# The opening of an eight-core Mamba-attention layer kernel: x in five pieces, the first two projection units side by side, the norm's root earlier

## The chip, the cores and the metric

The kernel runs on all eight cores of one Trainium2 chip. Every core takes 64 of the 512 prompt tokens and one of the eight sample tokens, but multiplies the full sequence where the scan and the attention need it. Nothing is exchanged between cores. The metric is the device time in microseconds (us) of the slowest core; lower is better.

## The reference

One layer of a hybrid model, in float32. The normed input is projected once; eight differential-attention heads and sixteen state-space heads read the projection, and their outputs are joined and projected again. A squared-ReLU MLP and a gated per-layer embedding follow. The part that matters here is the beginning:

```
u = _rmsnorm(hp, g_mix[i])                       # u = x * rsqrt(mean(x*x) + eps) * g_mix
q, k, v, z, xbc, dt = _split_proj(u, w_in[i])    # u @ w_in, cut into its parts
...
lam = exp(sum(lambda_q1*lambda_k1)) - exp(sum(lambda_q2*lambda_k2)) + lam_init
...
xs, bm, cm, dtv, a = _ssm_inputs(_causal_conv(xpad, conv_w[i], conv_b[i]), dt, dt_bias[i], a_log[i])
```

x has 2048 features (16 tiles of 128) and, per core, 516 token columns. The division by the norm is done late: the kernel multiplies x times g_mix with the weights and scales the product by `rstd`, the reciprocal root of the mean square of x.

## The kernel before

**Units.** The weights come as 208 units of 1 MB (128 partitions by 2048 numbers), in an order fixed by `UNITS`: X0, X1, Q0, Q1, Q2, Q3, X2, Q4, ... These are units 0, 1, 2 and so on. SyncE's queue loads them into `raw` (four slots while the first stage lasts); the load of a unit waits until the unit that last used the slot has been multiplied (`BEFORE`). For precision each unit is split in two: ScalarE writes the high part `wh` (L523, three slots, `HBEFORE`), VectorE subtracts it from `raw` and leaves the low part `wl` (L806). TensorE multiplies high by high, high by low and low by high. x is split in the same way, tile by tile, into `uhl`: ScalarE L544, VectorE L821.

**Steps.** The array `ORDER` holds steps, and each engine walks them by itself, with semaphores between. Step 0 multiplies X0, step 1 X1, step 2 Q0 and Q1 with the sum of squares of x between them, step 3 Q2 and Q3, step 4 X2. A "full" unit (X, B, K, V) runs `full_hi` (64 matmuls, L1345) and then `full_lo` (32, L1362). An "own" unit (Q, Z, C) has 8 high matmuls (L1387) and 4 low ones (L1391). ScalarE and VectorE emit their splits ahead of the steps by `hi_upto(n)` and `lo_upto(n)`, which mean "all units below n that aren't done yet"; `AHEAD` is 3, 4, 6, 7, 9 for steps 0 to 4. Behind the splits of a step stands its `side(s)`: in step 0 VectorE scales X0's product by `rstd` (L881), ScalarE starts the convolution (L583), VectorE adds three taps (L901); in step 1 ScalarE takes the sigmoid (L602) and VectorE multiplies by it (L908). In step 2 L881 reads X1. X2 uses the PSUM banks of X0, so TensorE waits for X0's L881 before X2.

**The opening.** SyncE issues x in eight pieces of two tiles, with the two halves of unit 0 after the first and the fourth piece, and then whole units. ScalarE splits x and unit 0, issues five small loads (vectors, tables, page numbers, w_dt, p), squares x in four chunks (L556) with the high parts of units 1 and 2 between, and forms the high parts of units 3 to 5. VectorE adds the squares in three additions (L828 once, L833 twice), with low parts between. TensorE sums over the partitions after Q0 (L1328). Then come the small works on ScalarE and VectorE in this order: the split of w_dt (L561, L836) and of p (L563, L838), the lambda products and sums (L842, L844), the exponential of lambda (L565), six small operations of VectorE on lambda (L846 to L852), the root of the mean square (L567) and its reciprocal (L854). A ScalarE function that isn't in the loaded table set gets an ACT_TABLE_LOAD ahead of it.

Of the kernel before, what the change touches and what calls it, by code (L numbers as in the profile page):

```python
# [192 lines left out]
def build(nc, d, d_out):  # L193
    with ExitStack() as ctx:
# [28 lines left out]
        r_own = r_u + (N_SLOTS - N_FIRST) * block_  # L223

        CHUNK = KT * 2 * N * 4
        OWNED = slice(0, OWN + 1)

        def stationary(name, where):
# [112 lines left out]
        def sems(name, n):  # L341
            return [sem(f"{name}{i}") for i in range(n)]
# [9 lines left out]
        act_step, dve_step, pool_step = sem("act_chain"), sem("dve_chain"), sem("pool_chain")  # L352
        q_clear = sem("q_blocks_cleared")

        x_in = sems("x_landed", KT // 2)
        g_in = sem("g_mix_landed")
        tab_in, vec_in, pt_in, wdt_in, p_in, st_in = (sem(n + "_landed") for n in
                                                      ("tables", "vectors", "page_rows", "w_dt", "p", "state"))
# [42 lines left out]
        f_rdy, st_hi, st_lo = (sem(n) for n in ("activations_ready", "activations_hi", "activations_lo"))  # L401
        h_in, h_res, h3_f = sem("own_x_landed"), sem("h_ready"), sem("h3_ready")
        e_cp, e_fin, end_landed = sem("embedding_copied"), sem("e_ready"), sem("last_half_landed")
        start_landed = sem("first_unit_second_half_landed")
        f_sq, h_g, f_y, f_y2 = sem("h3_squared"), sem("h3_gained"), sem("y_ready"), sem("y_ready_pool")
        out_done = sem("outputs_stored")
        k_out_done, v_out_done = sem("k_stored"), sem("v_stored")
# [24 lines left out]

        def halves(w):

            return [slice(0, UNIT)] if 0 < w < len(UNITS) - 1 else [slice(0, UNIT // 2), slice(UNIT // 2, UNIT)]

        def pieces(w, e):

            return w + e + (2 if w > 0 else 1)

        def wait_dead(eng, slot):

# [10 lines left out]
        def bank_pair(f):  # L453
            return 2 * (f % 2)
# [32 lines left out]
        @block.sync  # L487
        def _(sp):
            sp.dma_start(gmix, d["g_mix"]).then_inc(g_in, 16)
            for c in range(KT // 2):  # L490
                sp.dma_start(xt[:, 2 * c:2 * c + 2], d["x"][:, 2 * c:2 * c + 2]).then_inc(x_in[c], 16)
                if c in (0, 3):
                    part_ = halves(0)[c // 3]
                    sp.dma_start(raw[SLOT[0]][:, part_], d["w"][0][:, part_])\
                        .then_inc(start_landed if c else landed[SLOT[0]], 16)
            for w in range(1, len(UNITS)):
                if BEFORE[w] is not None:
                    sp.wait_ge(unit_done, BEFORE[w] + 1)
                elif w >= W_TWO:
                    wait_dead(sp, SLOT[w])  # L500
                for i, part_ in enumerate(halves(w)):
                    sp.dma_start(raw[SLOT[w]][:, part_], d["w"][w][:, part_])\
                        .then_inc(end_landed if i else landed[SLOT[w]], 16)
            sp.wait_ge(f_y2, 1)
            sp.dma_start(d_out["y"][:, Y_DVE:], et[:, Y_DVE:]).then_inc(out_done, 16)
# [3 lines left out]
        def _(act):  # L509
# [4 lines left out]
            def split_hi(w, i):  # L514

                if i == 0:
                    act.wait_ge(landed[SLOT[w]], 16 * LANDING[w])
                elif w:
                    act.wait_ge(end_landed, 16)
                else:  # L520
                    act.wait_ge(start_landed, 16)
                part_ = halves(w)[i]
                A(wh[HSLOT[w]][:, part_], raw[SLOT[w]][:, part_], ACT.Copy).then_inc(hi_done, 1)  # L523

# [13 lines left out]
            act.wait_ge(init, 1)  # L538
            step(A(md[:, 0:1], epsc[:, 0:1], ACT.Copy))
            act.wait_ge(g_in, 16)  # L540
            for c in range(KT // 2):
                act.wait_ge(x_in[c], 16)
                for k in range(2 * c, 2 * c + 2):
                    A(uhl[:, k, 0], xt[:, k], ACT.Copy, scale=gmix[:, k:k + 1]).then_inc(u_hi, 1)  # L544
                if c in (0, 3):
                    split_hi(0, c // 3)
            emitted[0] = 1
            act.dma_start(vec, d["vectors"]).then_inc(vec_in, 16)
            act.dma_start(tab, d["tables"]).then_inc(tab_in, 16)
            act.dma_start(ptab, d["pages"]).then_inc(pt_in, 16)  # L550
# [2 lines left out]
            for c in range(4):  # L553
                if c >= 2:
                    act.wait_ge(x_red, 1)
                A(sqs[c % 2], xt[:, 4 * c:4 * c + 4], ACT.Square).then_inc(x_sq, 1)  # L556
                if c < 2:
                    hi_upto(c + 2)
            hi_upto(AHEAD[2])
            act.wait_ge(wdt_in, 16)  # L560
            A(wdthl[:, :, 0:NSH], wdt, ACT.Copy).then_inc(small_hi, 1)  # L561
            act.wait_ge(p_in, 16)
            A(phl[:, :, 0], pin, ACT.Copy).then_inc(small_hi, 1)  # L563
            act.wait_ge(lam_s, 2)
            A(lams, lams, ACT.Exp).then_inc(lam_e, 1)  # L565
            act.wait_ge(x_sum, 1)
            A(pair(rstd, TH), ps[:, 4:6, 0:TH], ACT.Sqrt, bias=epsc[:, 0:1], scale=1.0 / D_MODEL).then_inc(x_rt, 1)  # L567

            def side(s):

# [226 lines left out]
        def _(dve):  # L797
# [21 lines left out]
            for k in range(KT):  # L819
                dve.wait_ge(u_hi, k + 1)  # L820
                stt(uhl[:, k, 1], xt[:, k], gmix[:, k:k + 1], uhl[:, k, 0].bitcast(F32), ALU.mult, ALU.subtract)\  # L821
                    .then_inc(u_lo, 1)
                if k in (2, 7):
                    split_lo(0, k // 7)
            emitted[0] = 1
            lo_upto(2)
            dve.wait_ge(x_sq, 2)
            tt(part, sqs[0], sqs[1], ALU.add).then_inc(x_red, 1)  # L828
            lo_upto(3)
            for c in range(2, 4):  # L830
                dve.wait_ge(x_sq, c + 1)
                dve.wait_ge(x_red, c - 1)
                tt(part, part, sqs[c % 2], ALU.add).then_inc(x_red, 1)  # L833
            lo_upto(AHEAD[2])
            dve.wait_ge(small_hi, 1)
            tt(wdthl[:, :, NSH:], wdt, wdthl[:, :, 0:NSH].bitcast(F32), ALU.subtract).then_inc(small_lo, 1)  # L836
            dve.wait_ge(small_hi, 2)
# [12 lines left out]
            step(tt(lamp[:, 0, 0:2], T["hcol"], lamv, ALU.mult))  # L850
            step(tt(lamc, lamp[:, 0, 0:1], lamp[:, 0, 1:2], ALU.add))
            step(ts(wsub, V["g_sub"], 1.0 - LAM_INIT, None, ALU.mult))  # L852
            dve.wait_ge(x_rt, 1)
            dve.reciprocal(rstd, rstd).then_inc(x_rc, 1)  # L854
            dve.wait_ge(x_rc, 1)

            def side(s):

# [453 lines left out]
        def _(pe):  # L1312
# [4 lines left out]
            def block_of(w, k, lo):  # L1317
                return part_of(w, lo)[:, k * P:(k + 1) * P]

            LATE = 4  # L1320

            def sum_of_squares():

                pe.wait_ge(init, 1)
# [4 lines left out]
                last.then_inc(x_sum, 1)  # L1329
                pe.wait_ge(tab_in, 16)  # L1330

            def full_hi(u):

                w, f = W[u], FULL[u]
                if f >= 2:
                    wait_read(pe, f - 2)
                pe.wait_ge(hi_done, pieces(w, 0))
                for k in range(KT):
                    if w == 0:
                        if k == KT // 2:  # L1340
                            pe.wait_ge(hi_done, pieces(0, 1))
                        pe.wait_ge(u_lo, k + 1)
                    for part_ in range(2):
                        for i in range(2):
                            mm(ps[:, bank_pair(f) + i, 0:TH], block_of(w, k, False),  # L1345
                               uhl[:, k, part_, i * TH:(i + 1) * TH], start=k == 0 and part_ == 0, stop=False)
                    if w == 0 and k >= LATE:

                        pe.wait_ge(lo_done, pieces(0, 2 * k // KT))
                        for i in range(2):  # L1350
                            mm(ps[:, bank_pair(f) + i, 0:TH], block_of(w, k, True),
                               uhl[:, k, 0, i * TH:(i + 1) * TH], start=False, stop=False)

            def full_lo(u):

                w, f = W[u], FULL[u]
                pe.wait_ge(lo_done, pieces(w, len(halves(w)) - 1))
                for k in range(KT):
                    if w == 0 and k >= LATE:
                        continue  # L1360
                    for i in range(2):
                        last = mm(ps[:, bank_pair(f) + i, 0:TH], block_of(w, k, True),  # L1362
                                  uhl[:, k, 0, i * TH:(i + 1) * TH], start=False, stop=k == (LATE if w == 0 else KT) - 1)
                last.then_inc(unit_done, 1)

            def last_full_unit(tiles):
# [41 lines left out]
            def first_part_unit(s):  # L1408
                kind, t = ORDER[s]
                if (kind, t) == ("X", 1):  # L1410
                    own_unit(STEP_UNITS[1][0])
                    sum_of_squares()
                    own_unit(STEP_UNITS[1][1])
                elif kind in ("X", "B") or s == 1:
                    u = ("X", 1) if s == 1 else (kind, t)
                    full_hi(u)
                    full_lo(u)
# [392 lines left out]
```

## Time and profile before

| | us |
|---|---|
| median of 3 runs | 978.07 |
| the runs | 977.32, 978.07, 1022.94 |
| profiled execution, its own time | 977.11 |
| its span, first to last instruction of the slowest core (core 7) | 975.6 |
| spans of all cores | 968.9 to 975.6 |

The profiled execution's time is 1.5 us more than its span; what lies around the span isn't touched by the change. Its granted TensorE clock over the span was 0.981 on core 7 and 0.979 to 0.985 on all cores.

### The profile page before, as it was taken

The page shows a single profiled execution, that of the slowest core. Times are in us where ns is not written, and L with a number is a line of the kernel's source. Part 1 is how long each engine was busy: PE and PEld are TensorE (multiplying, and loading weights), DVE is VectorE, ACT ScalarE, POOL GpSimd, SP SyncE. Part 2 cuts the span into 40 slices and gives each one's busy share as a digit, 9 for nine tenths or more (in the row PEclk, how much of TensorE's full clock was granted, in tenths as well). Part 3 has the DMA queues.
Part 4 walks back from the last instruction along what each step waited for, and adds up shares of the span by engine and source line. Part 5 has one row for each costly group of instructions (what it writes and reads, how often), then busy time and mean ns, then how long its engine had stood idle before and what let it go on. Part 6 is the DMA issues. An engine that isn't in the chain of part 4 may idle for free.

```text
span 975.6 us, 14626 instructions; the slowest of 8 cores (968.9 to 975.6 us)
## 1 busy us (share of the span) xinstructions
PE 910.7 (93%) x5329; PEld 668.0 (68%) x5329; DVE 712.9 (73%) x628; ACT 510.2 (52%) x450; POOL 126.8 (13%) x111
## 2 busy tenths in 40 slices
PE   4979999999999979998999999999999999999995
PEld 4859898899799979998655556555554544544453
DVE  5657655566458965787599998888777777777785
ACT  5644543434121223322677777777665666666673
POOL 0021010123226720542000030000000000000000
PEclk9979999999999989999899999999999999999998
DMA  8664564535456645669799999999999999999990
GB/s 263 217 171 130 178 210 132 173 113 85 87 173 216 207 139 91 196 198 309 223 318 338 341 340 336 337 341 338 336 338 339 341 335 335 343 338 342 330 330 30
DMA packets 42309, 242.30 MB, mean 248 GB/s; under 512 B 9216, under 2 KB 9728, under 8 KB 16128
## 3 DMA queue, kind: packets, MB, share of 16 engines
q1 hardware_dynamic: 31392, 220.46, 69.0%
q0 software_dynamic: 4608, 16.78, 5.4%
q10 hardware_dynamic: 6240, 4.13, 2.0%
q8 instruction: 44, 0.72, 0.3%
q14 instruction: 25, 0.20, 0.1%
HBM read 239.19 MB, written 2.17 MB: 247 GB/s over the span
## 4 chain that ended last, share of the span: by engine, by line
PE 54%; DMA 24%; DVE 8%; issue 7%; ACT 4%; POOL 1%; SPq 1%; ACTq 0%; DVEq 0%; POOLq 0%
DMA raw<-in_w 22%; PE ps L1387 16%; PE ps L1345 15%; PE ps L1391 9%; PE ps L1362 7%; DVE wl L806 3%; ACT wh L523 3%; DMA xt<-in_x 1%; DMA page<-in_cache_k,pidx 1%; PE ps L1438 1%; PE ps L1587 1%; PE ps L1618 1%; PE ps L1608 1%; DVE vsum L1081 1%; PE ps L1677 1%
## 5 line engine op out<-in xcount | busy, mean ns | idle before, releaser
L806 DVE TENSOR_TENSOR wl<-raw,wh 128x2048 fp32r<-128x2048 f32 (+1 forms) x208 | 479.8, 2314 | 128.9 <-ACT wh L523 127.7
L523 ACT ACTIVATE wh<-raw 128x2048 fp32r<-128x2048 f32 (+1 forms) x208 | 391.8, 1895 | 126.8 <-DMA raw<-in_w 115.2
L1345 PE MATMUL ps<-uhl,wh 128*128 128x258 f32 x1600 | 211.6, 293 | 25.6 <-ACT wh L523 20.8
L1345 PEld LDWEIGHTS ps<-uhl,wh 128*128 128x128 f32 x1600 | 204.5, 197 | 32.3 <-issue 31.5
L1387 PE MATMUL ps<-wh,u 128*65 128x512 f32 x640 | 161.7, 394 | 0.6 <-DVE u L1180 0.5
L1387 PEld LDWEIGHTS ps<-wh,u 128*65 128x65 f32 x640 | 84.5, 136 | 58.3 <-issue 3.1
L1362 PE MATMUL ps<-uhl,wl 128*128 128x258 f32 x776 | 98.2, 284 | 0.0
L1387 PE MATMUL ps<-wh,hid 128*65 128x512 f32 x384 | 96.7, 394 | 0.6 <-ACT wh L523 0.6
L1362 PEld LDWEIGHTS ps<-uhl,wl 128*128 128x128 f32 x776 | 94.8, 189 | 0.5 <-issue 0.5
L1391 PE MATMUL ps<-wl,u 128*65 128x512 f32 x320 | 87.5, 394 | 3.7 <-DVE wl L806 3.6
L1387 PEld LDWEIGHTS ps<-wh,hid 128*65 128x65 f32 x384 | 51.1, 135 | 38.9 <-issue 4.8
L1391 PEld LDWEIGHTS ps<-wl,u 128*65 128x65 f32 x320 | 42.4, 135 | 37.3 <-issue 9.1
L1387 PE MATMUL ps<-wh,mix 128*65 128x512 f32 x256 | 64.9, 395 | 1.2 <-ACT wh L523 1.2
L1391 PE MATMUL ps<-wl,hid 128*65 128x512 f32 x192 | 53.2, 399 | 7.6 <-DVE wl L806 6.7
L1308 POOL TENSOR_TENSOR et<-et,ry 128x396 f32<-128x396 f32 x1 | 1.0, 952 | 390.2 <-DVE ry L1192 390.2
L1387 PEld LDWEIGHTS ps<-wh,mix 128*65 128x65 f32 x256 | 33.9, 136 | 24.1 <-issue 2.0
L1391 PEld LDWEIGHTS ps<-wl,hid 128*65 128x65 f32 x192 | 22.6, 135 | 37.1 <-issue 27.5
L583 ACT ACTIVATE cs<-xr,vec 128x512 f32<-128x512 f32 x10 | 8.2, 816 | 57.0 <-DVE xr L881 41.4
L1387 PE MATMUL ps<-wh,uhl 128*65 128x512 f32 (+1 forms) x160 | 37.0, 375 | 0.0
L1391 PE MATMUL ps<-wl,mix 128*65 128x512 f32 x128 | 35.0, 395 | 1.3 <-DVE wl L806 1.1
L740 ACT ACTIVATE tok<-ps 65x512 f32<-65x512 f32 x32 | 18.6, 587 | 30.0 <-PE ps L1391 26.3
L901 DVE SCALAR_TENSOR_TENSOR cs<-xr,vec,cs 128x512 f32<-128x512 f32 x30 | 22.5, 752 | 12.4 <-ACT cs L583 10.3
(312 smaller groups left out, 760.9 us busy)
## 6 DMA issues: line engine op xcount, KB each, us to landing
raw<-in_w SPq DMA_DIRECT2D x204, 1024.0 KB, 17.7
xt<-in_x SPq DMA_DIRECT2D x8, 516.0 KB, 11.4
raw<-in_w SPq DMA_DIRECT2D x4, 512.0 KB, 17.6
tab<-in_tables ACTq DMA_DIRECT2D x1, 651.0 KB, 14.3
ht<-in_x ACTq DMA_DIRECT2D x1, 528.0 KB, 5.4
st<-in_state ACTq DMA_DIRECT2D x1, 512.0 KB, 9.6
out_ssm_p<-xdd ACTq DMA_DIRECT2D x1, 512.0 KB, 4.3
out_ssm_s<-st ACTq DMA_DIRECT2D x1, 512.0 KB, 4.7
```

What stands on the lines that cost most here:

```text
L523: A(wh[HSLOT[w]][:, part_], raw[SLOT[w]][:, part_], ACT.Copy).then_inc(hi_done, 1)
L740: A(tok[g % 2][OWNED], ps[OWNED, g % 4], ACT.Copy).then_inc(tok_cp, 1)
L806: tt(wl[SLOT[w]][:, part_], raw[SLOT[w]][:, part_], wh[HSLOT[w]][:, part_].bitcast(F32), ALU.subtract).then_inc(lo_done, 1)
L901: ins = stt(cs[n % 2], xr[n % 2][:, i:i + SEQ], cw[:, n, i:i + 1], cs[n % 2], ALU.mult, ALU.add)
L1081: ins = stt(vsum[:, cols], page[p % 4][:, cols], ws[:, p, h:h + 1], vsum[:, cols], ALU.mult, ALU.add)
L1345: mm(ps[:, bank_pair(f) + i, 0:TH], block_of(w, k, False), uhl[:, k, part_, i * TH:(i + 1) * TH], start=k == 0 and part_ == 0, stop=False)
L1362: last = mm(ps[:, bank_pair(f) + i, 0:TH], block_of(w, k, True), uhl[:, k, 0, i * TH:(i + 1) * TH], start=False, stop=k == (LATE if w == 0 ...
L1387: mm(acc, stationary_of(rows[q], part_), moving_of(q, False), start=first and q == 0 and part_ == 0, stop=False)
L1391: last = mm(acc, stationary_of(rows[q], 0), moving_of(q, True), start=False, stop=final and q == len(rows) - 1)
L1438: last = mm(ps[0:m, b + i, 0:TH], wdthl[:, k, 0:m], uhl[:, k, x, i * TH:(i + 1) * TH], start=k == 0 and x == 0, stop=k == KT - 1 and x == 1)
L1587: last = mm(ps[:, 6, o0:o0 + OWN], vtok[:, c, h * P:(h + 1) * P], wt[h % 2][:, c], start=c == 0, stop=c == 3)
L1608: last = mm(ps[:, 6, c * OWN:(c + 1) * OWN], sco[h % 2][:, c * P:(c + 1) * P], rmat[h % 2], start=True, stop=True)
```

## The change

- x comes in five pieces (tiles 0-1, 2-3, 4-7, 8-11, 12-15) rather than eight. Units 0 and 1 both come in halves, the first halves after the first piece and the second halves after the third, so all of unit 1 is now ahead of tiles 8 to 15 in SyncE's queue.
- TensorE multiplies X0 and X1 in turn, two tiles at a time, in step 0; step 1 is empty for it. Of each half it takes the high parts first and then both low parts.
- ScalarE splits the halves of units 0 and 1 in the x loop, squares x chunk after chunk with only unit 2 between the second and third, and forms units 3 and 4. Then it waits for the sum, takes the root, forms units 5 and 6 and only then does the small works.
- VectorE forms low parts up to unit 4 (before: unit 5), then waits for the root, takes the reciprocal, and then does the small works. The walk over the steps is as before.

```diff
+        X_CHUNKS = [range(0, 2), range(2, 4), range(4, 8), range(8, 12), range(12, 16)]
-            return [slice(0, UNIT)] if 0 < w < len(UNITS) - 1 else [...]
+            return [slice(0, UNIT)] if 1 < w < len(UNITS) - 1 else [...]
# SyncE
-            for c in range(KT // 2):
-                sp.dma_start(xt[:, 2 * c:2 * c + 2], d["x"][:, 2 * c:2 * c + 2]).then_inc(x_in[c], 16)
-                if c in (0, 3):
-                    part_ = halves(0)[c // 3]
+            for c, tiles in enumerate(X_CHUNKS):
+                tiles = slice(tiles.start, tiles.stop)
+                sp.dma_start(xt[:, tiles], d["x"][:, tiles]).then_inc(x_in[c], 16)
+                if c in (0, 2):
+                    for w in range(2):
+                        part_ = halves(w)[c // 2]
# ScalarE, after the x loop and the five small loads
             for c in range(4):
                 if c >= 2:
                     act.wait_ge(x_red, 1)
                 A(sqs[c % 2], xt[:, 4 * c:4 * c + 4], ACT.Square).then_inc(x_sq, 1)
-                if c < 2:
-                    hi_upto(c + 2)
-            hi_upto(AHEAD[2])
+                if c % 2:
+                    hi_upto(3 + c // 2)
+            hi_upto(5)
+            act.wait_ge(x_sum, 1)
+            A(pair(rstd, TH), ps[:, 4:6, 0:TH], ACT.Sqrt, bias=epsc[:, 0:1], scale=1.0 / D_MODEL).then_inc(x_rt, 1)
+            hi_upto(7)
             act.wait_ge(wdt_in, 16)
             A(wdthl[:, :, 0:NSH], wdt, ACT.Copy).then_inc(small_hi, 1)
             act.wait_ge(p_in, 16)
             A(phl[:, :, 0], pin, ACT.Copy).then_inc(small_hi, 1)
             act.wait_ge(lam_s, 2)
             A(lams, lams, ACT.Exp).then_inc(lam_e, 1)
-            act.wait_ge(x_sum, 1)
-            A(pair(rstd, TH), ps[:, 4:6, 0:TH], ACT.Sqrt, bias=epsc[:, 0:1], scale=1.0 / D_MODEL).then_inc(x_rt, 1)
# VectorE
-                if k in (2, 7):
+                if k in (1, 7):
                     split_lo(0, k // 7)
-            emitted[0] = 1
-            lo_upto(2)
+                    split_lo(1, k // 7)
+            emitted[0] = 2
             dve.wait_ge(x_sq, 2)
             tt(part, sqs[0], sqs[1], ALU.add).then_inc(x_red, 1)
             lo_upto(3)
             for c in range(2, 4):
                 dve.wait_ge(x_sq, c + 1)
                 dve.wait_ge(x_red, c - 1)
                 tt(part, part, sqs[c % 2], ALU.add).then_inc(x_red, 1)
-            lo_upto(AHEAD[2])
+            lo_upto(5)
+            dve.wait_ge(x_rt, 1)
+            dve.reciprocal(rstd, rstd).then_inc(x_rc, 1)
+            dve.wait_ge(x_rc, 1)
             dve.wait_ge(small_hi, 1)
...
-            dve.wait_ge(x_rt, 1)
-            dve.reciprocal(rstd, rstd).then_inc(x_rc, 1)
-            dve.wait_ge(x_rc, 1)
# TensorE: step 0 runs this, step 1 nothing
+            def first_two_units():
+                us = (("X", 0), ("X", 1))
+                for half in range(2):
+                    k0 = half * KT // 2
+                    for k2 in range(k0, k0 + KT // 2, 2):
+                        pe.wait_ge(u_lo, k2 + 2)
+                        for u in us:
+                            if k2 == k0:
+                                pe.wait_ge(hi_done, pieces(W[u], half))
+                            for k in (k2, k2 + 1):
+                                products(u, k, False)
+                    for u in us:
+                        pe.wait_ge(lo_done, pieces(W[u], half))
+                        for k in range(k0, k0 + KT // 2):
+                            last = products(u, k, True, k == KT - 1)
+                        if half:
+                            last.then_inc(unit_done, 1)
```

`products(u, k, lo)` issues the four matmuls of tile k against the high part of a unit, or the two against its low part.

## Rows read from the trace of the kernel before

**Rows 1.** Page: busy time by engine, DMA by slice in tenths, chain by engine

```profile
PE 910.7 (93%) x5329; PEld 668.0 (68%) x5329; DVE 712.9 (73%) x628; ACT 510.2 (52%) x450; POOL 126.8 (13%) x111
DMA  8664564535456645669799999999999999999990
PE 54%; DMA 24%; DVE 8%; issue 7%; ACT 4%; POOL 1%; SPq 1%; ACTq 0%; DVEq 0%; POOLq 0%
```

**Rows 2.** Stretches: length, busy time (count) by engine, clock, DMA share, GB/s

```profile
80.00:100.00 20.00, 20.00 (x140) 17.08 (x140) 11.34 (x11) 8.47 (x8) 2.99 (x5) 1.00 0.51 161
...
800.00:900.00 100.00, 93.71 (x391) 49.25 (x390) 74.52 (x39) 62.67 (x36) 0.00 (x0) 1.00 1.00 339
```

**Rows 3.** Chain that ended last, 43 to 101 us: start, duration, what

```profile
43.49 6.55 DMA raw<-in_w
...
75.74 3.84 PE ps L1362 x32
...
86.40 7.72 PE ps L1345 x64
...
98.39 1.86 PE ps L1387 x8
100.25 0.92 PE ps L1391 x4
```

**Rows 4.** Timeline, 9 to 33 us: start, duration, what, idle before and releaser

```profile
11.21 2.06 PE L1345 MATMUL ps<-uhl,wh 128*128 128x258 f32 x8 [11.21 <-ACT wh L523]
...
17.53 1.34 ACT L544 ACTIVATE uhl<-xt,gmix 128x516 fp32r<-128x516 f32 x2 [0.43 <-DMA xt<-in_x]
...
23.05 0.73 ACT L544 ACTIVATE uhl<-xt,gmix 128x516 fp32r<-128x516 f32 x1 [0.64 <-DMA xt<-in_x]
...
26.33 1.93 ACT L556 ACTIVATE sqx<-xt 128x2064 f32<-128x2064 f32 x1 [1.94 <-issue]
...
28.16 1.89 ACT L523 ACTIVATE wh<-raw 128x2048 fp32r<-128x2048 f32 x1
...
30.20 9.38 PE L1345 MATMUL ps<-uhl,wh 128*128 128x258 f32 x64 [2.36 <-ACT wh L523]
...
32.37 2.30 DVE L828 TENSOR_TENSOR part<-sqx,sqx 128x2064 f32<-128x2064 f32 x1
```

**Rows 5.** Timeline, 36 to 69 us: sum of squares, small works, root

```profile
36.86 4.72 DVE L833 TENSOR_TENSOR part<-part,sqx 128x2064 f32<-128x2064 f32 x2
...
46.04 3.64 PE L1328 MATMUL ps<-part,ones 128*128 128x258 f32 x16
...
52.14 2.34 DVE L806 TENSOR_TENSOR wl<-raw,wh 128x2048 fp32r<-128x2048 f32 x1 [3.51 <-ACT wh L523]
...
54.40 0.43 DVE L836 TENSOR_TENSOR wdthl<-wdt,wdthl 128x256 fp32r<-128x256 f32 x1
...
55.78 0.20 ACT L565 ACTIVATE lams<-lams 128x2 f32<-128x2 f32 x1 [3.23 <-DVE lams L844]
56.00 1.28 ACT L567 ACT_TABLE_LOAD   x1
...
57.30 0.69 ACT L567 ACTIVATE rstd<-ps,epsc 128x516 f32<-128x516 f32 x1
57.41 0.15 DVE L852 TENSOR_SCALAR wsub<-vec 128x1 f32<-128x1 f32 x1
58.09 3.38 DVE L854 RECIPROCAL rstd<-rstd 128x516 f32<-128x516 f32 x1 [0.52 <-ACT rstd L567]
61.71 0.69 DVE L881 TENSOR_TENSOR xr<-ps,rstd 128x516 f32<-128x516 f32 x1 [0.24 <-DVE rstd L854]
...
65.25 10.48 PE L1345 MATMUL ps<-uhl,wh 128*128 128x258 f32 x64 [7.27 <-ACT wh L523]
66.00 1.28 ACT L602 ACT_TABLE_LOAD   x1 [0.90 <-DVE cs L901]
68.03 0.69 DVE L908 TENSOR_TENSOR cs<-cs,xr 128x512 f32<-128x512 f32 x1 [2.16 <-ACT xr L602]
```

More of the change, by code:

```diff
@@ L353, in build @@
         q_clear = sem("q_blocks_cleared")
-        x_in = sems("x_landed", KT // 2)
+        x_in = sems("x_landed", len(X_CHUNKS))
         g_in = sem("g_mix_landed")
@@ L403, in build @@
         e_cp, e_fin, end_landed = sem("embedding_copied"), sem("e_ready"), sem("last_half_landed")
-        start_landed = sem("first_unit_second_half_landed")
+        start_landed = sems("first_units_second_half_landed", 2)
         f_sq, h_g, f_y, f_y2 = sem("h3_squared"), sem("h3_gained"), sem("y_ready"), sem("y_ready_pool")
@@ L433, in halves @@
         def halves(w):
-            return [slice(0, UNIT)] if 0 < w < len(UNITS) - 1 else [slice(0, UNIT // 2), slice(UNIT // 2, UNIT)]
+            return [slice(0, UNIT)] if 1 < w < len(UNITS) - 1 else [slice(0, UNIT // 2), slice(UNIT // 2, UNIT)]
         def pieces(w, e):
-            return w + e + (2 if w > 0 else 1)
+            return 1 + w + 2 * e if w < 2 else w + e + 3
         def wait_dead(eng, slot):
@@ L489, in _ @@
             sp.dma_start(gmix, d["g_mix"]).then_inc(g_in, 16)
-            for c in range(KT // 2):
-                sp.dma_start(xt[:, 2 * c:2 * c + 2], d["x"][:, 2 * c:2 * c + 2]).then_inc(x_in[c], 16)
-                if c in (0, 3):
-                    part_ = halves(0)[c // 3]
-                    sp.dma_start(raw[SLOT[0]][:, part_], d["w"][0][:, part_])\
-                        .then_inc(start_landed if c else landed[SLOT[0]], 16)
-            for w in range(1, len(UNITS)):
+            for c, tiles in enumerate(X_CHUNKS):
[4 more added lines that the diff above has]
+                        part_ = halves(w)[c // 2]
+                        sp.dma_start(raw[SLOT[w]][:, part_], d["w"][w][:, part_])\
+                            .then_inc(start_landed[w] if c else landed[SLOT[w]], 16)
+            for w in range(2, len(UNITS)):
                 if BEFORE[w] is not None:
@@ L517, in split_hi @@
                     act.wait_ge(landed[SLOT[w]], 16 * LANDING[w])
-                elif w:
+                elif w < 2:
+                    act.wait_ge(start_landed[w], 16)
+                else:
                     act.wait_ge(end_landed, 16)
-                else:
-                    act.wait_ge(start_landed, 16)
                 part_ = halves(w)[i]
@@ L540, in _ @@
             act.wait_ge(g_in, 16)
-            for c in range(KT // 2):
+            for c, tiles in enumerate(X_CHUNKS):
                 act.wait_ge(x_in[c], 16)
-                for k in range(2 * c, 2 * c + 2):
+                for k in tiles:
                     A(uhl[:, k, 0], xt[:, k], ACT.Copy, scale=gmix[:, k:k + 1]).then_inc(u_hi, 1)
-                if c in (0, 3):
-                    split_hi(0, c // 3)
-            emitted[0] = 1
+                if c in (0, 2):
+                    split_hi(0, c // 2)
+                    split_hi(1, c // 2)
+            emitted[0] = 2
             act.dma_start(vec, d["vectors"]).then_inc(vec_in, 16)
@@ L822, in _ @@
                     .then_inc(u_lo, 1)
-                if k in (2, 7):
+                if k in (1, 7):
                     split_lo(0, k // 7)
-            emitted[0] = 1
-            lo_upto(2)
+                    split_lo(1, k // 7)
+            emitted[0] = 2
             dve.wait_ge(x_sq, 2)
@@ L1318, in block_of @@
                 return part_of(w, lo)[:, k * P:(k + 1) * P]
-            LATE = 4
             def sum_of_squares():
@@ L1330, in sum_of_squares, with products @@
                 pe.wait_ge(tab_in, 16)
+            def products(u, k, lo, stop=False):
+                w, f = W[u], FULL[u]
+                for part_ in range(1 if lo else 2):
+                    for i in range(2):
+                        last = mm(ps[:, bank_pair(f) + i, 0:TH], block_of(w, k, lo),
+                                  uhl[:, k, part_, i * TH:(i + 1) * TH], start=k == 0 and not lo and part_ == 0, stop=stop)
+                return last
+            def first_two_units():
[15 more added lines that the diff above has]
+                            last.then_inc(unit_done, 1)
             def full_hi(u):
@@ L1338, in full_hi @@
                 for k in range(KT):
[L1339 to L1352, printed above, removed]
+                    products(u, k, False)
             def full_lo(u):
-                w, f = W[u], FULL[u]
-                pe.wait_ge(lo_done, pieces(w, len(halves(w)) - 1))
+                pe.wait_ge(lo_done, pieces(W[u], 0))
                 for k in range(KT):
[L1359 to L1363, printed above, removed]
+                    last = products(u, k, True, k == KT - 1)
                 last.then_inc(unit_done, 1)
@@ L1413, in first_part_unit @@
                     own_unit(STEP_UNITS[1][1])
[L1414 to L1417, printed above, removed]
+                elif (kind, t) == ("X", 0):
+                    first_two_units()
+                elif s == 1:
+                    pass
+                elif kind in ("X", "B"):
+                    full_hi((kind, t))
+                    full_lo((kind, t))
                 elif kind == "V" and t == 7:
```

## The prediction

> **What bounds the kernel now.** I began with the page's shares. TensorE is busy for 93% of the span, and the chain that ended last is 54% TensorE and 24% DMA. From the twentieth slice on the DMA engines are full, before that they are half idle [rows 1]. The table of stretches says the same: TensorE is busy without a break from 80 to 100 us with the DMA share at 0.51, and from 800 to 900 us the DMA share is 1.00 at 339 GB/s [rows 2]. The reader is to see two phases in series. The second one's stream of loads starts only when the first has multiplied its way through, so a microsecond won or lost in the opening should arrive at the end whole. The change touches the first 80 us alone, hence one number decides: when X2 is done. It is done at 75.74 + 3.84 = 79.6 us now [rows 3].
>
> Then I read the timeline of the opening for TensorE's gaps. There are two that matter. Before X1 it idles 2.36 us [rows 4]. Before X2 it idles 7.27 us: X2's high part stands behind root, reciprocal, the first read of PSUM and ScalarE's convolution step [rows 5]. Each gap also costs clock. X2's high matmuls take 10.48 us [rows 5] where a later unit takes 7.72 [rows 3], a loss of 2.76 us. The 64 of X1 take 9.38 us [rows 4], also more than 7.72.
>
> **When x is in.** From the x piece that is used at 17.53 to the last at 23.05 us, three pieces of 516 KB landed in 5.5 us [rows 4], or 3.57 us per 1000 KB. Unit 1's 1024 KB now come ahead of the last x, which costs 3.65 us: the last piece lands at 26.7. The bounds are 0 (the larger pieces make up all of it) and 3.65; I take the upper, because the pieces already follow each other with no pause. ScalarE's five load issues take it from 23.05 to the first square at 26.33 [rows 4]; they are queued while the tile splits run, so this stays about 3.3 us with four tiles in the piece (four splits of 0.7 us fit into it; 1.4 us more if they don't overlap). Squares start at 30.0.
>
> **X0 and X1.** Together they have 2 x (64 + 32) matmuls, 2 x (7.72 + 3.84) = 23.1 us at full clock [rows 3]. The first tiles are multiplied from 11.2 us on, 8 matmuls in 2.06 us [rows 4], half the later pace, and the tiles come slower than TensorE could take them. From 16 us on TensorE has work nearly without a pause. I estimate that both are done between 37.5 and 39.3 us, take 38.5, against 43.4 now (30.20 + 9.38 + 3.84, X1's start [rows 4] and durations [rows 3, 4]). This is what the first part of the change gives, 5 us, and the next step takes it away.
>
> **The sum of squares.** Two squares and one addition: 2 x 1.83 (start of the square to start of what follows it [rows 4]) + 0.1, then 2.30 [rows 4], so the first addition ends 6.1 us after the squares begin. Then unit 2's low part (2.3) and two additions (4.72 [rows 5]): 13.1 in all, at 43.1 us. It was 41.6 before (36.86 + 4.72 [rows 5]). The split of unit 1 no longer stands between the squares, which gives 2.2, but x is 3.65 later. Q0 needs 1.86 + 0.92 = 2.8 us [rows 3] and is done at 41.3, so TensorE waits 1.8 us for the additions. The sum over partitions takes 3.64 [rows 5] and ends at 46.8. It ended at 46.04 + 3.64 = 49.7 before. Of the 5 us 2.9 are left.
>
> **Root to first read of PSUM.** Counted from the end of the sum, T. Before, the read (L881) starts at T + 12.0 (61.71 - 49.7 [rows 5]). After: table load 1.28 and root 0.69 give T + 2.1, the reciprocal 3.38 gives T + 5.6 [rows 5]. But VectorE's next instruction waits for the split of w_dt, and on ScalarE that is now queued behind the high parts of units 5 and 6 (2 x 1.85 [rows 4]; unit 6 also waits for Q1, T + 2.8, which is over by then). They end at T + 5.8. L836 then starts at T + 6.2. From L836 to the exponential is 55.78 - 54.40 = 1.4 us, and from there to the end of L852 (57.41 + 0.15) another 1.8 [rows 5]. In between stands one table load more, since the exponential has come behind the root: before, it had none, while root and sigmoid each had one of 1.28 us [rows 5]. In all 6.2 + 1.4 + 1.3 + 1.8 = T + 10.7. So the reciprocal's advance is mostly eaten by the small works behind it. The read starts at 57.5, 4.2 us sooner than now.
>
> The trace shows the price of a switch as 1.28 us (from 56.00 to the root's start at 57.30 [rows 5]). The Trainium skill, "ScalarE: Activation LUTs", section "Table sets: the hidden batching unit", says to do all exponentials together and then all roots, which speaks against this order. Its section on the load's cost puts one switch at about 2.66 us; by that figure the forecast would be 1.4 us later.
>
> **What is late next.** Q3 is unit 5. Its high part comes in time, at T + 4. Its low part was formed ahead of the small works (L806 at 52.14 [rows 5]). Now VectorE stops at unit 4, and `AHEAD` emits unit 5 only in step 2, behind the sides of steps 0 and 1. That is behind the read, the taps, ScalarE's sigmoid with its table load and the product L908. From the start of the read to the end of L908 is 68.03 + 0.69 - 61.71 = 7.0 us [rows 5], the low part adds 2.3. TensorE has done Q3's high matmuls by about 54 us and stands until 57.5 + 9.4 = 66.9. In X2's way before was only the high part of unit 6, which the change has moved forward. So the 7.27 us gap isn't closed. It moves ahead of Q3's four low matmuls and grows to some 12.7 us.
>
> **The sum.** From 66.9: Q3's low part 0.92, X2 11.56, and the slow clock's 2.76 as before [rows 3, 5]. X2 is done at 82.1 against 79.6, 2.5 us later. On the profiled execution's own 977.1 that is 979.6; its median of the three runs shown is 1 us higher, so I give 980. The longer gap can't add much to the clock's price, since after 7.27 us the clock was already down. Everything behind X2 is the same code and has no slack to absorb it: TensorE runs full from 80 us on [rows 2].
>
> **Rivals.**
> - *Q3's low part isn't the last wait* (the change does what its order suggests). X2 would start when X0 has been read, 57.5 + 0.8 = 58.3. With the same slow start it would end 14.3 later at 72.6, giving 970. The 7.27 us gap speaks for it as the prize. Against it stands the order of VectorE's instructions. Chance 5%.
> - *The larger pieces bring x as early as before.* The Trainium skill, "DMA: Bandwidth & Descriptors", section "Bandwidth", asks for transfers of at least 1 MiB. As a mechanism of this kernel: x at 23.0 puts the additions at 39.5, but then T is set by TensorE, 38.5 + 2.8 + 3.7 = 45.1, 1.7 sooner than above. The result is 978.3. The unbroken landings speak against it. Somewhat later products would make it the same as the forecast. Chance 13%.
> - *Unit 4's load takes the place of the sum.* Its slot comes free when X0 is done: before, that was ahead of X1's start at 30.20 [rows 4], now it is near 36.6, since X0 and X1 end together. A load behind such a wait took 6.55 us [rows 3], so unit 4 lands near 43.2 and its high part ends at 45.1. On ScalarE the root is queued behind it. If unit 4 lands after 44.9, the root is late by the difference. With X0 done at 38.4 and a load of 10 us that is 3.5 us more: 983.5. Chance 12%.
> - *TensorE's clock stays low through X0 and X1*, because the early tiles come with pauses. This is the slower side. The products must be done by 40.2 us (43.1 - 2.8 - 0.1); each microsecond past it adds one. All 192 matmuls at half clock need 46 us from 11 us on, T = 57 + 2.8 + 3.7 = 63.7, which adds 17: near 997, just over 2%. In the trace the slow stretch at X1 ends within 14 or so matmuls (1.66 us lost of 9.38 [rows 4]). Against it: from 16 us on work is there without pause. Chance 4%, most of it in the milder part.
>
> **How the numbers follow.** The forecast with its bounds has 66%: 978.5 if the products of X0 and X1 set T, 982 if ScalarE's five issues don't overlap the four tile splits (1.4 more) and the profiled execution's 977.1 is read as the median's 978.1. A range from 976 to 984 takes in the second and third rival with the scatter of undisturbed runs (0.8 us between the two lower ones) and leaves out the first and the fourth. A measurement tells this kernel from no change at about 2%, 958.5 to 997.6; nearly all cases lie inside. Faster 1%, same 97%, slower 2%.
>
> **What would show it.** In the profile after: last x landed near 26.7, first square near 30; X0 and X1 done near 38.5; the sum's matmuls ending near 46.8; root directly after; a new ACT_TABLE_LOAD ahead of the exponential; L881 first at 57.5; TensorE idle some 12 us ahead of four L1391 matmuls, released by VectorE's L806; X2 done at 82. I am wrong if TensorE's long gap is gone, or if it stands elsewhere, or if X2 is done before 79.6.

## The result and the profile after

| | before | after |
|---|---|---|
| median of all 6 runs, us | 979.36 | 985.62 |
| second median (see below), us | 978.4 (4 runs) | 985.3 (5 runs) |
| profiled execution | 977.11 | 985.96 |
| its span (spans of all cores) | 975.6 (968.9 to 975.6) | 984.4 (977.4 to 984.4) |
| X0's product read (L881, after L886), median over the cores | 61.6 | 59.7 |
| X3's product read, median over the cores | 97.8 | 101.9 |

The ratio of the changed kernel to the one before is 1.006, with a 95% interval of 1.0041 to 1.0078, or 4 to 7.6 us slower. The forecast was 980.0 with a range up to 984: right in its sign and place, too small in its size. In two of the six runs before and in one after, some cores ran slower; the ratio and the second medians leave these runs out. Line numbers of the kernel after differ from those before: L881 is L886, L806 is L811, L1345 and L1362 are both L1340, L1387 and L1391 are L1400 and L1404, L1328 is L1331.

First, the timeline of the slowest core after (core 2), where x comes in and is squared: start, duration, engine and line, what, count, and in brackets the idle time before and who ended it. It answers to [rows 4].

```profile
16.32 1.34 ACT L547 ACTIVATE uhl<-xt,gmix 128x516 fp32r<-128x516 f32 x2 [0.20 <-DMA xt<-in_x]
...
18.94 7.34 PE L1340 MATMUL ps<-uhl,wh 128*128 128x258 f32 x48 [0.61 <-DVE uhl L826]
...
27.18 0.73 ACT L547 ACTIVATE uhl<-xt,gmix 128x516 fp32r<-128x516 f32 x1 [0.55 <-DMA xt<-in_x]
27.29 0.39 ACTq L552 DMA_DIRECT2D vec<-in_vectors  x1
...
30.13 1.84 ACTq L555 DMA_DIRECT2D wdt<-in_w_dt  x1
...
32.96 3.75 ACT L560 ACTIVATE sqx<-xt 128x2064 f32<-128x2064 f32 x2 [3.20 <-issue]
...
37.68 4.00 PE L1340 MATMUL ps<-uhl,wl 128*128 128x258 f32 x32
```

The last x arrives at 27.18 instead of 23.05 us. The squares start 5.8 us behind it, before it was 3.3: ScalarE's queue spends the time issuing its five loads (one of them takes 1.84 us), while four tile splits run beside it. Core 2 has the longest such wait; over the eight cores it is 3.2 to 5.8 us, and it was 2.7 to 4.4 before. TensorE has X0 and X1 done at 37.68 + 3.84 = 41.5.

Then the same core around the gaps; it answers to [rows 5] and to X2 in [rows 3].

```profile
41.32 4.72 DVE L838 TENSOR_TENSOR part<-part,sqx 128x2064 f32<-128x2064 f32 x2
...
46.19 3.72 PE L1331 MATMUL ps<-part,ones 128*128 128x258 f32 x16 [1.73 <-DVE part L838]
...
50.00 0.69 ACT L565 ACTIVATE rstd<-ps,epsc 128x516 f32<-128x516 f32 x1 [2.00 <-PE ps L1331]
...
50.80 3.38 DVE L841 RECIPROCAL rstd<-rstd 128x516 f32<-128x516 f32 x1 [0.35 <-ACT rstd L565]
...
55.14 0.42 DVE L844 TENSOR_TENSOR wdthl<-wdt,wdthl 128x256 fp32r<-128x256 f32 x1 [0.97 <-ACT wdthl L568]
...
56.50 1.28 ACT L572 ACT_TABLE_LOAD   x1 [1.26 <-DVE lams L852]
57.79 0.20 ACT L572 ACTIVATE lams<-lams 128x2 f32<-128x2 f32 x1
...
59.82 0.70 DVE L886 TENSOR_TENSOR xr<-ps,rstd 128x516 f32<-128x516 f32 x1 [0.24 <-DVE wsub L860]
...
64.11 1.28 ACT L607 ACT_TABLE_LOAD   x1 [2.69 <-DVE cs L906]
...
66.75 2.28 DVE L811 TENSOR_TENSOR wl<-raw,wh 128x2048 fp32r<-128x2048 f32 x1
...
69.18 1.94 PE L1404 MATMUL ps<-wl,uhl 128*65 128x512 f32 x4 [11.92 <-DVE wl L811]
...
70.92 8.82 PE L1340 MATMUL ps<-uhl,wh 128*128 128x258 f32 x64
```

The reader is to see the 11.92 us in front of four matmuls of Q3, ended by VectorE's low part. The gap is there on every core, 11.91 to 13.02 us. That low part stands behind the first read, the taps, the sigmoid with its table load (64.11) and the product behind it, as forecast. The gap of 7.27 us ahead of X2 [rows 5] is gone, as X2 follows Q3 at once. X2 is done at

```profile
71.12 12.45 PE ps L1340 x96
```

(from the chain that ended last), 83.6 us, where it was 79.6 on the slowest core before. The granted clock was at its upper level, 2.4 GHz (1.00), where the gap begins. From 61 us on it was at its lower one, 1.2 GHz (0.50), and Q3's four low matmuls and X2's first ones ran at that. Stretches of core 2: length, busy time by engine, clock, DMA share, GB/s:

```profile
57.00:59.00 2.00, 0.26 (x2) 0.00 (x0) 0.48 (x4) 0.99 (x2) 0.00 (x0) 1.00 0.89 332
...
61.00:63.00 2.00, 0.00 (x0) 0.00 (x0) 1.37 (x2) 0.42 (x1) 0.00 (x0) 0.50 0.21 86
...
66.00:68.00 2.00, 0.00 (x0) 0.00 (x0) 1.86 (x2) 0.04 (x1) 1.04 (x1) 0.50 0.00 0
...
70.00:72.00 2.00, 2.00 (x9) 1.64 (x8) 1.25 (x2) 1.14 (x2) 0.08 (x1) 0.50 0.00 0
...
74.00:76.00 2.00, 2.00 (x19) 2.00 (x18) 2.00 (x3) 2.00 (x2) 0.00 (x0) 1.00 0.99 414
```

### The profile page after: what moved, and what is told of

Read it like the earlier page. It is cut to its first block, busy times and chain, and to the rows that moved or that the text cites. A ratio compares the mean times of both kernels' runs of the same rounds, so it can differ in the third digit from the quotient of the medians.

```text
span 984.4 us, 14608 instructions; the slowest of 8 cores (977.4 to 984.4 us)
## 1 busy us (share of the span) xinstructions
PE 913.2 (93%) x5329; PEld 665.7 (68%) x5329; DVE 711.4 (72%) x629; ACT 509.4 (52%) x451; POOL 126.6 (13%) x111
## 4 chain that ended last, share of the span: by engine, by line
PE 51%; DMA 25%; DVE 10%; issue 6%; ACT 4%; POOL 1%; SPq 1%; ACTq 0%; DVEq 0%; POOLq 0%
DMA raw<-in_w 24%; PE ps L1340 20%; PE ps L1400 15%; PE ps L1404 9%; DVE wl L811 4%; ACT wh L526 2%; DMA xt<-in_x 2%; DVE page L1024 1%; PE ps L1454 1%; PE ps L1603 1%; PE ps L1624 1%; PE ps L1634 1%; DVE sc L1025 1%; POOL xtok L1258 1%; PE ps L1693 1%
## 5 line engine op out<-in xcount | busy, mean ns | idle before, releaser
L811 DVE TENSOR_TENSOR wl<-raw,wh 128x2048 fp32r<-128x2048 f32 (+1 forms) x209 | 481.3, 2312 | 124.7 <-ACT wh L526 123.5
L1340 PE MATMUL ps<-uhl,wh 128*128 128x258 f32 x1600 | 207.7, 291 | 18.2 <-ACT wh L526 14.2
L1340 PEld LDWEIGHTS ps<-uhl,wh 128*128 128x128 f32 x1600 | 202.0, 195 | 24.7 <-issue 23.8
L1400 PE MATMUL ps<-wh,u 128*65 128x512 f32 x640 | 161.9, 395 | 1.1 <-DVE u L1185 0.6
L1400 PEld LDWEIGHTS ps<-wh,u 128*65 128x65 f32 x640 | 84.3, 136 | 59.1 <-issue 4.0
L1340 PE MATMUL ps<-uhl,wl 128*128 128x258 f32 x800 | 101.1, 284 | 0.0
L1400 PE MATMUL ps<-wh,hid 128*65 128x512 f32 x384 | 96.9, 394 | 1.5 <-ACT wh L526 1.1
L1340 PEld LDWEIGHTS ps<-uhl,wl 128*128 128x128 f32 x800 | 97.7, 189 | 0.5 <-issue 0.5
L1404 PE MATMUL ps<-wl,u 128*65 128x512 f32 x320 | 87.6, 395 | 4.5 <-DVE wl L811 4.4
L1400 PEld LDWEIGHTS ps<-wh,hid 128*65 128x65 f32 x384 | 50.9, 135 | 41.4 <-issue 8.1
L1404 PEld LDWEIGHTS ps<-wl,u 128*65 128x65 f32 x320 | 42.1, 135 | 39.5 <-issue 12.3
L1400 PE MATMUL ps<-wh,mix 128*65 128x512 f32 x256 | 64.9, 395 | 0.3 <-ACT wh L526 0.2
L1404 PE MATMUL ps<-wl,hid 128*65 128x512 f32 x192 | 53.2, 398 | 8.0 <-DVE wl L811 7.0
L1400 PEld LDWEIGHTS ps<-wh,mix 128*65 128x65 f32 x256 | 33.7, 136 | 23.8 <-issue 2.2
L1404 PEld LDWEIGHTS ps<-wl,hid 128*65 128x65 f32 x192 | 22.6, 135 | 37.1 <-issue 27.2
L1404 PE MATMUL ps<-wl,mix 128*65 128x512 f32 x128 | 35.0, 395 | 2.3 <-DVE wl L811 2.2
L1400 PE MATMUL ps<-wh,uhl 128*65 128x512 f32 (+1 forms) x160 | 37.0, 375 | 0.0
L886 DVE TENSOR_TENSOR xr<-ps,rstd 128x516 f32<-128x516 f32 x18 | 12.4, 690 | 31.4 <-PE ps L1340 31.2
## 6 DMA issues: line engine op xcount, KB each, us to landing
raw<-in_w SPq DMA_DIRECT2D x6, 512.0 KB, 13.3
```

Of the source, the lines that this page charges most:

```text
L811: tt(wl[SLOT[w]][:, part_], raw[SLOT[w]][:, part_], wh[HSLOT[w]][:, part_].bitcast(F32), ALU.subtract).then_inc(lo_done, 1)
L886: tt(pair(dst, TH), ps[:, bank_pair(f):bank_pair(f) + 2, 0:TH], pair(rstd, TH), ALU.mult)\
L1340: last = mm(ps[:, bank_pair(f) + i, 0:TH], block_of(w, k, lo), uhl[:, k, part_, i * TH:(i + 1) * TH], start=k == 0 and not lo and part_ == ...
L1400: mm(acc, stationary_of(rows[q], part_), moving_of(q, False), start=first and q == 0 and part_ == 0, stop=False)
L1404: last = mm(acc, stationary_of(rows[q], 0), moving_of(q, True), start=False, stop=final and q == len(rows) - 1)
```

## The experiments

Each kernel ran beside the kernel before on the same chip, so the ratio is what is compared. Runs e1 to e4 share one chip, e0, e5, e6 and e7 a second, e8 and e9 a third, e10 and e11 a fourth. "X3's read" is the start of VectorE's fourth read of a full unit, the median over the eight cores. It was 97.8 in the profile of before and 96.6 in the control's (e0), so for e5, e6 and e7 the 96.6 is the figure to compare with; the other chips have no profile of the kernel before.

| kernel | ratio to before (95%) | first read | X3's read |
|---|---|---|---|
| the change | 1.0060 (1.0041 to 1.0078) | 59.7 | 101.9 |
| the change again (e9) | 1.0116 (1.0059 to 1.0173) | 60.4 | 102.8 |
| e2, loads and first units only | 0.9986 (0.9966 to 1.0006) | 59.5 | 95.9 |
| e3, root and order only | 1.0064 (1.0043 to 1.0085) | 60.4 | 103.2 |
| e1, low part of Q3 ahead | 1.0032 (1.0016 to 1.0048) | 61.1 | 98.1 |
| e4, e1 + issues behind squares | 1.0003 (0.9981 to 1.0026) | 59.3 | 97.0 |
| e0, before again | 1.0014 (0.9984 to 1.0044) | 60.4 | 96.6 |
| e5, e1 + low part of X2 ahead | 0.9977 (0.9964 to 0.9990) | 60.0 | 94.4 |
| e7, e1 + small works behind | 0.9998 (0.9982 to 1.0013) | 56.0 | 96.9 |
| e6, all of these | 0.9976 (0.9962 to 0.9989) | 54.8 | 94.1 |
| e8, e6 + Q4 and Q5 ahead | 1.0007 (0.9987 to 1.0027) | 55.6 | 97.4 |
| e10, e5 + issues | 0.9984 (0.9962 to 1.0006) | 59.2 | 93.6 |
| e11, e2 + issues | 0.9989 (0.9967 to 1.0010) | 58.7 | 94.9 |

**Which part loses: e2 and e3.** e2 keeps the loads and `first_two_units` and puts the small works, root and reciprocal back in the order of before (`hi_upto(AHEAD[2])`, `lo_upto(AHEAD[2])`). e3 is the kernel before with only the second part:

```diff
-            hi_upto(AHEAD[2])
+            hi_upto(5)
+            act.wait_ge(x_sum, 1)
+            A(pair(rstd, TH), ps[:, 4:6, 0:TH], ACT.Sqrt, ...).then_inc(x_rt, 1)
+            hi_upto(7)
...
-            lo_upto(AHEAD[2])
+            lo_upto(5)
+            dve.wait_ge(x_rt, 1)
+            dve.reciprocal(rstd, rstd).then_inc(x_rc, 1)
```

> Only the first part of the change: x in five pieces, units 0 and 1 in halves and multiplied in turn; small works, root and reciprocal in the order of the kernel before, low parts up to unit 5 ahead of them. Theory A: the sum ends near 49.9 as in both kernels, the first read near 61.5, X2 starts near 65 as before: ratio 1.000 within 0.002. Rival B (x is late by 3 to 4 us and that is the loss): ratio 1.004 or more.

> Only the second part of the change: loads and the first two units as before, but root, reciprocal and units 5 and 6 in the order of the changed kernel. Theory A: the gap of some 12 us ahead of Q3's low matmuls is there, X2 is done near 83.5, ratio 1.004 to 1.006. Rival B: no loss, since x isn't late: ratio 1.000 or less.

e3 alone has the whole loss, 1.0064. Its slowest core (5) shows the same gap in the same place:

```profile
62.57 0.70 DVE L882 TENSOR_TENSOR xr<-ps,rstd 128x516 f32<-128x516 f32 x1 [0.24 <-DVE wsub L856]
...
71.94 1.94 PE L1392 MATMUL ps<-wl,uhl 128*65 128x512 f32 x4 [12.64 <-DVE wl L807]
```

e2's X3 is read 1.9 us sooner than in the profile of before; its ratio is not told from 1. So the late x is no loss by itself. Rival B, in which it is, falls in both kernels. e3 moves the root and units 5 and 6 as well as the low part, so it shows which part of the change loses, and not yet which line of it.

**Is it Q3's low part: e1.** One line more than the change:

```diff
             dve.reciprocal(rstd, rstd).then_inc(x_rc, 1)
             dve.wait_ge(x_rc, 1)
+            lo_upto(6)
```

> The changed kernel with one line more: VectorE forms the low part of unit 5 (Q3) right after the reciprocal, ahead of the small works. Theory A (Q3's low part behind the sides of steps 0 and 1 is what costs): TensorE has no 12 us gap ahead of Q3's low matmuls; the first read of PSUM comes 1.4 us later than in the changed kernel (61.2 on its slowest core), X2 starts about 1 us after it and is done near 76, 7.5 us sooner than in the changed kernel and 4 sooner than before: ratio to before 0.996. Rival B (the longer gap is only the place where the lateness of x shows; the sum of squares sets everything): X2 is still done near 82 and the ratio stays at 1.004 or more.

The gap of 12 us is gone and X3's read is back at 98.1, but I had expected 4 us of gain against before (0.996), and the kernel is still slower than before, 1.0032 with an interval that leaves out 1. So the one line takes away about half of the change's loss by the ratio, and nearly all of its lateness at X3 (3.8 of 4.1 us). Theory A was right on where that loss came from and wrong on what would be left. Core 1, the slowest of e1:

```profile
60.67 0.70 DVE L887 TENSOR_TENSOR xr<-ps,rstd 128x516 f32<-128x516 f32 x1 [0.24 <-DVE wsub L861]
...
61.62 10.67 PE L1341 MATMUL ps<-uhl,wh 128*128 128x258 f32 x64 [3.97 <-DVE xr L887]
...
71.70 2.28 DVE L811 TENSOR_TENSOR wl<-raw,wh 128x2048 fp32r<-128x2048 f32 x1
...
74.13 5.59 PE L1341 MATMUL ps<-uhl,wl 128*128 128x258 f32 x32 [1.84 <-DVE wl L811]
```

X2's high part starts 3.6 us sooner than before, right behind the first read, and then its low part waits for VectorE. From the first read to the end of unit 6's low part VectorE needs 71.70 + 2.28 - 60.67 = 13.3 us, since the sides of steps 0, 1 and 2 stand between. That was so before as well (the first read at 61.71 [rows 5], X2's low matmuls at 75.7 [rows 3]); X2's own high part just covered it. This is theory C.

**Theory C: e5 and e7.** e5 takes that low part out of the chain; e7 brings the first read forward instead, by moving the small works behind step 0's side:

```diff
# e5, VectorE's walk over the steps
                 if s <= S_TAIL:
                     side(s)
+                if s == 0:
+                    lo_upto(7)
# e7, on ScalarE and on VectorE; the works themselves are unchanged
+                if s == 0:
+                    small_works()
```

> As e1_low5, and VectorE forms the low part of unit 6 right behind step 0's side rather than in step 3. Theory C (found in e1_low5: VectorE's chain from the first read of PSUM to unit 6's low part, 13.3 us, ends last before X2's low matmuls, so X2 can't be done before that read + 17 us): X2's low matmuls follow its high ones with no gap, X2 is done some 15 us after the first read, near 76.5, 3 us sooner than in e1_low5: ratio to before 0.997 to 1.000. Rival D (the slow clock after the gap ahead of X2 sets X2's length): X2 is done at 78 to 79 and the ratio is within 0.001 of e1_low5's 1.003.

> As e1_low5, with only the small works moved behind step 0's side; unit 6's low part stays in step 3. Theory C: the first read of PSUM is near 57, X2 starts there, but its low matmuls wait for VectorE until the read + 13.3 + the small works' 4 us, so X2 is done at 78 to 79: ratio within 0.002 of 1.000. Rival (the small works ahead of the read are the whole loss): X2 is done near 72 and the ratio is 0.993.

e5 is the first kernel that is faster than before, 0.9977, as its theory had it. The slowest core of e5 (core 3) has no wait between X2's parts:

```profile
60.96 10.07 PE L1343 MATMUL ps<-uhl,wh 128*128 128x258 f32 x64 [4.28 <-DVE xr L887]
...
70.87 4.02 PE L1343 MATMUL ps<-uhl,wl 128*128 128x258 f32 x32
```

e7 reads X0 five us sooner than e1, multiplies X2's high part at full clock, and then pays nearly all of it back: X3's read is 1.2 us sooner than e1's and 0.3 later than the control's (core 1, its slowest):

```profile
57.32 0.69 DVE L897 TENSOR_TENSOR xr<-ps,rstd 128x516 f32<-128x516 f32 x1
...
58.80 7.87 PE L1353 MATMUL ps<-uhl,wh 128*128 128x258 f32 x64
...
73.42 5.82 PE L1353 MATMUL ps<-uhl,wl 128*128 128x258 f32 x32 [6.75 <-DVE wl L817]
```

Its 0.9998 is what theory C had asked for. The small works ahead of the read weren't the loss.

On this chip the whole kernel follows X3's read. Against the control's it is 2.2 us sooner in e5, 2.5 sooner in e6 and 0.3 later in e7, and the ratios give 2.2 us less, 2.3 less and 0.2 less.

**Where the next gain goes: e4, e6, e8, e10, e11.** e4, e10 and e11 move ScalarE's five `dma_start` behind the second square. e6 joins e5, e7 and these issues. e8 goes on from e6 and puts `hi_upto(9)` behind ScalarE's step 0 side, unit 7's low part behind VectorE's step 1 side and the small works behind step 3.

> As e1_low5, and ScalarE issues its five small loads after the first two squares rather than ahead of them. Theory: the issues hold the squares back by 2 to 3 us in the changed kernel, so the first square starts at 30 rather than 32, the sum ends some 2 us sooner and X2 is done 2 us sooner than in e1_low5: ratio to before 0.994. Rival: tables and vectors come so late that the small works or the sum wait for them, and nothing is won or 1 to 2 us are lost against e1_low5.

> As e5_low6, with ScalarE's five load issues behind the first two squares, and the small works on w_dt, p and lambda moved behind step 0's side on ScalarE and VectorE. Theory C: the first read of PSUM comes some 7 us after the end of the sum of squares (near 55), TensorE goes from Q3 to X2 with hardly a gap and at full clock, and X2 is done near 70 to 71, 9 us sooner than before: ratio 0.991. Rival: the small works now hold the convolution of X0 or Q4's operands, and 3 or more of these 9 us are lost after X2.

> As e6_small_behind, and the splits of Q4 and Q5 (units 7 and 8) moved ahead too: ScalarE forms their high parts right behind step 0's side, VectorE the low part of unit 7 behind step 1's; the small works go behind step 3's side. Theory C (the gain of 10 us at X2's end in e6_small_behind is taken back by Q4 waiting for ScalarE's high part of unit 7, 3.1 us, and by the slow clock behind it, as ScalarE's splits stand behind the sides of steps 1 to 3): TensorE goes through Q4, Q5 and X3 with no wait over 1 us, X3 is done some 6 to 8 us sooner than before, ratio 0.992 to 0.994. Rival: the waits move on once more (to the transposes of the convolution or to X3's operands) and the ratio stays at 0.997.

> e5_low6 with ScalarE's five load issues behind the first two squares; nothing else. e5_low6 gave 0.998; the issues gave 0.003 from e1_low5 to e4_low5_issue. If both add, 0.995 to 0.996. Rival (seen in e6_small_behind and e8_ahead): beyond 2 to 3 us of gain at X3 the opening is held by ScalarE's splits and the landing of units 7 and 8, so no more than 0.997.

> e2_loads_only with the five issues behind the first two squares. If the sum of squares still sets the first read of PSUM there, it comes 1 to 2 us sooner and the ratio is 0.996 to 0.997. Rival: in this order the first read hangs on unit 5's split and the small works, which wait for unit 5's load, and the ratio stays at 0.9986.

In e4 the squares start 2.5 us behind the last x on every core, against 3.6 to 5.9 in e1. Its ratio is 0.003 below e1's, but the two intervals overlap, and it misses the 0.994 that was expected. On e5 and e2 the same edit gave nothing (e10, e11), though more was expected of both. e6 misses its 0.991 too. Its X2 is done at 67.9 us, nearly 12 sooner than before. All but 2.5 us of it is lost again by X3's read, most of it here (core 7, its slowest):

```profile
56.31 7.87 PE L1355 MATMUL ps<-uhl,wh 128*128 128x258 f32 x64
...
64.02 4.00 PE L1355 MATMUL ps<-uhl,wl 128*128 128x258 f32 x32
...
73.82 3.65 PE L1415 MATMUL ps<-wh,uhl 128*65 128x512 f32 x8 [3.14 <-ACT wh L526]
77.27 1.85 PE L1419 MATMUL ps<-wl,uhl 128*65 128x512 f32 x4
```

Q4 waits for ScalarE's high part of unit 7 and then runs at half clock: 3.65 us for what takes 2.0 otherwise. e8 was to mend that. Its rival, that the waits move on once more, held, and at 1.0007 the ratio was worse than the rival's 0.997. ScalarE now waits for the load of unit 8 itself, Q5 waits for its low part behind the small works, and X3 for its high part (core 0, its slowest):

```profile
60.81 1.92 ACT L526 ACTIVATE wh<-raw 128x2048 fp32r<-128x2048 f32 x1 [2.00 <-DMA raw<-in_w]
...
80.32 1.85 PE L1422 MATMUL ps<-wl,uhl 128*65 128x512 f32 x4 [2.75 <-DVE wl L820]
...
84.22 9.28 PE L1358 MATMUL ps<-uhl,wh 128*128 128x258 f32 x64 [2.06 <-ACT wh L526]
```

**Scatter: e0 and e9.** The kernel before and the changed one, as they are.

> The kernel before, unchanged, as a control: ratio 1.000. Its profile tells whether the 2 us by which the changed kernel's time is later than its first 640 us are explained by the one profile of before being a fast one. Theory: the end comes 1 to 2 us later here than in that profile while X2 is done at the same time within 0.5. Rival: the end agrees with that profile within 0.5, and the extra 2 us belong to the change.

> The changed kernel once more, on the chip that e8_ahead runs on. If the loss is X2's 4 us and scatter, the ratio comes out nearer to 1.004; if the further 1.7 us belong to the change, it is 1.006 again and X2 is done 5 to 6 us later than before.

e0 ran on another chip, where the whole kernel takes 971.9 us, so it doesn't settle the 2 us at the end; it does show that X3's read differs by 1.2 us between two profiles of one kernel. In e9 X3's read is 5.0 us later than before, in the first profile 4.1, in e3 5.4. e9's six runs scatter widely (985.2 to 999.2 and one of 1046.5), which makes its 1.0116 a rough number: neither 1.004 nor 1.006, between which it was to decide. It agrees in sign.

## Why the prediction was wrong, step by step

- *The place of the loss* held: Q3's low part, 11.9 us of gap for 12.7 forecast, in the stated order of causes. e1 shows it by one line that removes the gap; e3 shows that the second part of the change brings it without the first.
- *When x is in* held: 27.2 (median of the cores 27.3, before 23.9) for 26.7.
- *The first square*, the step "this stays about 3.3 us", failed. It came at 32.96 on the slowest core (30.2 to 33.0 over the cores) for 30.0. The five issues took 27.29 to 32.91, 5.6 us, where they took 3.2 before (23.09 to 26.28). Over the cores they took 3.0 to 5.6 us, and 2.6 to 3.2 before. The new order of the loads brings that: with it alone (e2) they took 2.8 to 5.3 us, without it (e3) 2.9 to 3.2. What in the new order does it, the larger pieces, the halves or what is queued ahead, no run tells apart. e4 shows that the squares start 2.5 us after x when the issues stand behind them.
- *The sum of squares*, the term that this step feeds, was thus mis-sized: on core 2 it ended at 49.9 for 46.8, no sooner than the 49.7 before [rows 5]. Over the cores the median is 49.2, against 50.2 before, so 1 us was won where 2.9 were forecast. On four cores (1, 3, 5, 6) it is worse in another way: X0 and X1 were done early, TensorE idled 3.1 to 3.6 us where 1.8 were forecast, and the sum ran at the lower clock for 5.4 to 6.7 us where 3.64 were forecast. Core 1, and its stretch from 44 us with a clock of 0.50:

```profile
43.84 6.71 PE L1331 MATMUL ps<-part,ones 128*128 128x258 f32 x16 [3.12 <-DVE part L838]
...
44.00:46.00 2.00, 2.00 (x5) 1.63 (x6) 2.00 (x2) 0.21 (x1) 0.00 (x0) 0.50 0.87 344
```

- *X0 and X1 done at 38.5*: 37.3 to 42.5 over the cores, as the start of Q0 shows. The additions ended after Q0 on seven of the eight cores, so it set nothing there beyond the clock on the four early ones.
- *Root to first read*: 9.9 us for 10.7. The one table load more didn't come: the root has none now. Loads stand at 1.60, 56.50 and 64.11 us; before at 1.60, 56.00 and 66.00, and both kernels have 12 in all. With the root ahead of the exponential, no load stands between the one at 1.60 and the root, and only their order changed. So the new order, against which the prediction held the rule of the Trainium skill ("ScalarE: Activation LUTs", section "Table sets: the hidden batching unit") to do all exponentials together and then all roots, cost nothing here. The load ahead of the exponential took 1.29 us from its start to the exponential's (56.50 to 57.79). The Trainium skill ("ScalarE: Activation LUTs", section "What ACT_TABLE_LOAD costs") puts a switch at about 2.66 us, which this trace doesn't bear out.
- *From the read to X2's end*: 83.6 - 59.8 = 23.8 us for 24.6.
- *The sum*: X2 done at 83.6 for 82.1, 4.0 us later than before and not 2.5. That is the mis-sized term, the sum of squares' 3.1 us, less 1.6 won on the later steps. It accounts for 1.5 us of the miss and no more.
- *The rest*: some 0.9 us is the base. The forecast put 2.5 us on about 977.5, and the second median is 978.4. What is left, 2 us by the ratio (5.9 less 4.0) and 3 by the second medians, comes after X2. Counted by the ends of the same low parts, medians over the cores, the kernel after is 4.1 us later than before at 104 us, 4.8 at 652, 6.2 at 933, and 6.6 at the end of the span. The prediction, which let a microsecond of the opening arrive whole and no more, has no term for this growth. But it may not be particular to the change. Against the same profile of before, e2, which has no such gap and no loss by its ratio (its chip need not be the same), is 2.0 us sooner at 104 us, 1.9 sooner at 652 and 1.3 later at the end, and e1 goes from 0.3 later to 2.9. So the profile of before may have had a fast end. Against the control's profile X3's read of the kernel after is 5.3 us later, close to the ratio's 5.9. What is scatter and what belongs to the change stays open.
- *The rivals*: none decided. Unit 4 landed late enough for the third: its load ended the idle time of its split at 46.09 us, where the forecast had it at 43.2. As the sum was later still, the root didn't wait for the split on core 2; on core 0 it did, by 0.3 us (49.49 for a sum that ended at 49.08).

## What to carry to other kernels

When an engine's program is a fixed list, "do X earlier" means "do everything that was ahead of X later". Go through that list for each engine to the next thing that TensorE will ask for; here one low part slipped behind the side work of two steps and left a gap of 12 us, for a root that came 7 us sooner. A gap that is closed uncovers the next one: 3.6 us sooner at X2's start gave nothing until unit 6's low part was moved too, and 12 us at X2's end gave 2.5. Count issue instructions at the price of the queue they will meet, not of the one they met.

## What the runs showed of the hardware

- Two kernels with the same number of ACT_TABLE_LOADs (12 before and after) can differ in which functions have one ahead of them. Before, the exponential had none and the root had one at 56.00 us; after, the root had none and the exponential had one at 56.50. In both, the load before that was at 1.60 us. e8, whose exponential comes between two sigmoids, has 13.
- The same five DMA issues on ScalarE's queue took 2.6 to 3.2 us over the cores before and 3.0 to 5.6 after the change; e2 and e3 tie that to the order of SyncE's loads.
- On the four cores of the kernel after where TensorE had paused 3.06 to 3.61 us, the 16 matmuls of the sum took 5.41 to 6.71 us (granted clock 0.50 on core 1). On the four where it had paused 1.73 us or less, they took 3.72 us (granted clock 1.00 on core 2).
